# Rotary embedding in a two-layer encoder kernel: the halves of each head exchanged by DMAs instead of by ScalarE

## The chip, the core and the metric

One core of one Trainium2 chip runs the whole program. The metric is the device time of one execution in microseconds; the kernel before took 1051.72 us (median of 3 runs, 1051.58 to 1052.19).

## The reference

A trunk of two layers works on 512 tokens of width 1024, all in fp32. Each layer makes one combined input projection, feeds three parallel mixers (attention, a gated MLP over positions, a linear recurrence), gates and merges them, projects and adds the residual. The change touches only the rotary embedding of the attention's q (8 heads of 64) and k (2 heads of 64):

```python
def rope(x, positions):
    hd = x.shape[-1]
    inv_freq = ROPE_THETA ** (-jnp.arange(0, hd, 2, dtype=jnp.float32) / hd)
    ang = positions.astype(jnp.float32)[..., None] * inv_freq
    cos = jnp.cos(ang)[:, :, None, :]
    sin = jnp.sin(ang)[:, :, None, :]
    x1, x2 = x32[..., : hd // 2], x32[..., hd // 2:]
    out = jnp.concatenate([x1 * cos - x2 * sin, x2 * cos + x1 * sin], axis=-1)
...
        qa = rope(a_q.reshape(b_, s_, A_HEADS, A_HEAD_DIM), positions)
        ka = rope(a_k.reshape(b_, s_, A_KV_HEADS, A_HEAD_DIM), positions)
```

The second product needs, beside each half of a head, the other half.

## The kernel before

Projected values lie with features on the 128 partitions and the 512 tokens along the row, so a projected tile of 128 features holds two heads of 64, and exchanging the halves of a head means moving 32 partitions past 32 others: partitions 0-31 with 32-63, and 64-95 with 96-127.

The weights come in **units** of 256 columns (128 for k and v), and a unit is worked off in one or two **jobs** of 128 columns. Each job is a chain of 24 matmuls on TensorE (three products of 128x512 for each of eight slices of the depth, L420 to L422), because both factors are split into a high and a low part. The order is written out by hand. Jobs 0 and 1 are unit 0 and jobs 2 and 3 unit 1 (q), job 4 is unit 2 (k), job 5 is unit 3 (v), and jobs 6 and 7 are unit 4.

For each unit, SyncE (SP) loads `w_raw` (three buffers, so the load of unit u waits for the end of unit u-3, L355 and L356); ScalarE copies it to `w_hi` (L730); GpSimd computes the first half of `w_lo` = `w_raw` - `w_hi` (L966) and VectorE the second half (L1190). TensorE starts a job of a new unit when both halves of its `w_lo` are there (`claim`).

Every engine walks through the same job numbers, with its own list of things to do at each. What bears on the rotary embedding, r being the tile (0 to 3 for q, 4 for k):

- ScalarE empties the projected tile from PSUM: four copies of 32 partitions into `q_halves_swapped` (L746, L747), and one of 128 into `q_raw` (L748). There are three buffers of each. Tiles 0, 1 and 2 are emptied after `w_hi` of unit 2, tile 3 after `w_hi` of unit 3, tile 4 after `w_hi` of unit 4.
- VectorE makes four operations for each tile (L1200 to L1203): `q_raw` by cos, `q_halves_swapped` by sin, the sum, and the product with the norm. Its list is: `w_lo` of unit 2, tiles 0, 1 and 2, `w_lo` of unit 3, tile 3, `w_lo` of unit 4, tile 4, `w_lo` of unit 5. The dependence of each item on what comes ahead of it is the order of the queue alone.
- At the start of a layer SP first sends the side loads of that layer (`sp_w_rows`, `ln_g`, `ln_b`, `sp_b_rows`, `small`, L346 to L353), then its loads of units 3, 4, 5 and on.

The loop runs twice, once for each layer, with the same code.

Of the kernel before, what the change touches and what calls it, by code (L numbers as in the profile page):

```python
# [24 lines left out]
P = 128  # L25
KT = D // P
TB = T // P
A_HEADS, HD = 8, 64
# [43 lines left out]
WB, RB = 2, 3  # L72
# [23 lines left out]
def build(nc, x, positions, w_in, b_merge, w_branch, w_out, norm_g, final_g, attn_sinks, sp_w, sp_b,  # L96
# [3 lines left out]
    ACT = mybir.ActivationFunctionType  # L100
# [5 lines left out]
    with ctx:  # L106
# [8 lines left out]
        def at(name, shape, offset, dt=f32):  # L115
            return nc.alloc_sbuf_tensor_at(name, shape, dt, offset=offset)
# [40 lines left out]
        QS = at("q_halves_swapped", [P, 3, T], base[0] - 8 * KB)  # L157
# [8 lines left out]
        QR = at("q_raw", [P, 3, T], r_sg)  # L166
# [49 lines left out]
        def sem(name):  # L216
            return ctx.enter_context(nc.semaphore(name))
# [4 lines left out]
        def lsem(name):  # L222
            layer_sems.append(sem(name))
            return layer_sems[-1]
# [12 lines left out]
        vec_step, act_step, pool_step = lsem("vec_step"), lsem("act_step"), lsem("pool_step")  # L237
        vecs_ready = lsem("vecs_ready")
        rope_done, k_swapped = lsem("rope_done"), lsem("k_swapped")
        scores_done, negmax_ready, exp_done = lsem("scores_done"), lsem("negmax_ready"), lsem("exp_done")  # L240
        probs_ready, pT_done, pT_evac, pv_done = lsem("probs_ready"), lsem("pT_done"), lsem("pT_evac"), lsem("pv_done")
        oa_evac, first_zero = lsem("oa_evac"), lsem("first_zero")
# [37 lines left out]
        def bank_of(n):  # L280

            return M[n] if n < 2 else PJ[n % NJP]

        def evacuated(eng, n):

            which, value = EVAC_NO[n]
            eng.wait_ge(act_evac if which == "a" else vec_evac, value)


        def unit_load(layer, u):  # L290
            kind, i = UNITS[u]

            def w(col, n):
                return w_in[layer, :, col:col + n].rearrange("(k p) c -> p k c", p=P)

            buf = RAW[:, u % RB, :].rearrange("p (k c) -> p k c", c=UC)
            if kind == "mix":
                p, n = divmod(i, 3)
                rows = w_branch[layer, n, :, p * UC:(p + 1) * UC]
                return (buf[:, 0:4, :], rows.rearrange("(k p) c -> p k c", p=P))  # L300
            if kind == "out":
                return (buf, w_out[layer, :, i * UC:(i + 1) * UC].rearrange("(k p) c -> p k c", p=P))
            if kind in ("k", "v"):
                return (buf[:, :, 0:P], w(AK if kind == "k" else AV, P))
            if kind == "merge":
                p, n = divmod(i, 3)
                return (buf, w(MG + n * D + p * UC, UC))
            c0 = {"q": AQ, "ag": AG, "cf": CF, "cq": CQ, "ci": CI, "bv": BV, "bu": BU, "bg": BG, "cg": CG}[kind]
            return (buf, w(c0 + i * UC, UC))
# [11 lines left out]
        def load_weights(eng, layer, u):  # L321

            eng.dma_start(*unit_load(layer, u)).then_inc(first_in[u], 16)
# [8 lines left out]
        @block.sync  # L332
        def _(sp):
            sp.dma_start(CST[:, :], consts[:, :]).then_inc(cst_in, 16)
            for j in range(KT // 2):
                c = slice(2 * j * P, 2 * (j + 1) * P)
                sp.dma_start(XTOK[:, :, c], x[0, :, c].rearrange("(b p) d -> p b d", p=P)).then_inc(x_in[j], 16)
                if j == 1:
                    load_weights(sp, 0, 0)
            for u in range(1, RB):  # L340
                load_weights(sp, 0, u)
            sp.wait_ge(p_trig, 1)
            with sp.Fori(0, DEPTH) as layer:
                sp.wait_ge(layer_go, layer + 1)
                sp.sem_inc(layer_seen, 1)
                sp.dma_start(SPW[:, :, :], sp_w[layer].rearrange("g t s -> t g s")).then_inc(side_in, 16)  # L346
                sp.dma_start(LNG[:, :], sp_ln_g[layer].partition_broadcast(P)).then_inc(side_in, 16)
                sp.dma_start(LNB[:, :], sp_ln_b[layer].partition_broadcast(P)).then_inc(side_in, 16)
                for g in range(2):
                    sp.dma_start(SPB[g * HD:(g + 1) * HD, :, :],  # L350
                                 sp_b[layer].rearrange("(c g) t -> g c t", g=2)[g].partition_broadcast(HD))\
                      .then_inc(side_in, 16)
                sp.dma_start(SK, attn_sinks[layer].partition_broadcast(P)).then_inc(side_in, 16)  # L353
                for u in range(RB, NU):
                    sp.wait_ge(pj_done, JOBS_TO[u - RB])  # L355
                    sp.dma_start(*unit_load(layer, u)).then_inc(raw_in[u % RB], 16)  # L356

                for u in range(RB):
                    sp.wait_ge(pj_done, JOBS_TO[NU - RB + u])
                    load_weights(sp, DEPTH - 1, u)  # L360
                sp.drain().then_inc(layer_done, 1)
            sp.wait_ge(xg_lo, (DEPTH + 1) * KT)
            sp.dma_start(FGB[:, :], final_g.partition_broadcast(P)).then_inc(fg_in, 16)
            for n in E_OUT:
                half, tb = divmod(n, TB)
                c = slice(half * T, (half + 1) * T)

                if n in E_POOL:
                    sp.wait_ge(e_evac_pool, E_POOL.index(n) + 1)
                else:  # L370
                    sp.wait_ge(e_evac, E_VEC.index(n) + 1)
                sp.dma_start(out[0, tb * P:(tb + 1) * P, c], OUT[:, tb, c]).then_inc(out_sent, 16)
            sp.wait_ge(out_sent, 16 * 2 * TB)
# [301 lines left out]
        def _(act):  # L675
# [57 lines left out]
            def evac(n):  # L733
                u, t = JOBS[n]
                kind, i = UNITS[u]
                src = bank_of(n)[:, :]
                done = act_evac
                if kind in BY_VECTOR:
                    return
                act.wait_ge(pj_done, n + 1)  # L740
                if kind in ("q", "k"):
                    if n >= 3:
                        act.wait_ge(rope_done, n - 2)
                    for a in range(0, P, HD):
                        b, c = a + HD // 2, a + HD
                        act.activation(QS[a:b, n % 3, :], src[b:c], ACT.Copy)  # L746
                        act.activation(QS[b:c, n % 3, :], src[a:b], ACT.Copy)  # L747
                    act.activation(QR[:, n % 3, :], src, ACT.Copy).then_inc(done, 1)  # L748
                elif kind == "v":
                    act.activation(VF[:, :], src, ACT.Copy).then_inc(done, 1)  # L750
                else:
                    if kind == "bv" and i == 0 and t == 0:
                        act.wait_ge(scores_done, A_HEADS // 2)
                    dst, fn = (VC, ACT.Copy) if kind == "ci" else (GV, ACT.Gelu_apprx_tanh)
                    for b in range(2):
                        tb = 2 * t + b
                        last = act.activation(dst[:, tb, i * UC:(i + 1) * UC], src[:, b * UC:(b + 1) * UC], fn,
                                              scale=RT[:, tb:tb + 1])
                    last.then_inc(done, 1)
# [283 lines left out]
        def _(dve):  # L1043
            steps = [0]

            def chained(ins):

                steps[0] += 1
                ins.then_inc(vec_step, 1)
                dve.wait_ge(vec_step, steps[0])  # L1050
# [142 lines left out]
            def rope(r):  # L1193
                evacuated(dve, r)
                if r >= 1:
                    dve.wait_ge(rope_done, r)
                else:
                    dve.wait_ge(rstd_ready, 1)
                dst = QP[:, r, :] if r < 4 else KP[:, :]
                dve.tensor_tensor(out=R1[:, :], in0=QR[:, r % 3, :], in1=COS[:, :], op=ALU.mult)  # L1200
                chained(dve.tensor_tensor(out=R2[:, :], in0=QS[:, r % 3, :], in1=SIN[:, :], op=ALU.mult))
                chained(dve.tensor_tensor(out=R1[:, :], in0=R1[:, :], in1=R2[:, :], op=ALU.add))
                dve.tensor_tensor(out=dst, in0=R1[:, :], in1=RS[:, :], op=ALU.mult).then_inc(rope_done, 1)  # L1203
# [244 lines left out]
            for r, n in enumerate(ROPE_AT):  # L1448
                phase[n].append((rope, r))
# [93 lines left out]
```

## Time and profile before

| | us |
|---|---|
| median of 3 runs | 1051.72 |
| profiled execution | 1051.19 |
| its span, first to last instruction | 1049.4 |
| TensorE busy | 1018.5 |
| VectorE busy | 659.9 |
| ScalarE busy | 521.4 |
| GpSimd busy | 310.7 |

The span is the time between the first and the last instruction of the profiled execution; 1.8 us of its time lie outside. The busy time of TensorE is that of a pipelined engine: a matmul is shown with 0.39 us, and the next one starts 0.23 us after it. Times within the program are counted from the span's start; the first pass of the rotary embedding lies at 45 to 70 us, the second at 548 to 573 us.

### The profile page before, as it was taken

To read this page: it belongs to the slowest core of one execution; us is meant where nothing else is said; L and a number is where in the kernel's file an instruction comes from. 1 tells how busy PE (TensorE), PEld (TensorE's weight loads), DVE (VectorE), ACT (ScalarE), POOL (GpSimd) and SP (SyncE) were. 2 spreads that over 40 slices of the span, in tenths; PEclk is the share of its full clock that TensorE was granted. 3 is DMA by queue.
4 is the path that set the end of the run, shared out by engine and by line. 5 is a ranking of instruction groups with operands and counts; after the bars stand their busy time and mean duration, and the time that the engine had idled before them with its cause. 6 is when DMAs were issued, how large, how long until landed. Compare 5 with 4: busy or idle time off the path is not lost.

```text
span 1049.4 us, 15656 instructions
## 1 busy us (share of the span) xinstructions
PE 1018.5 (97%) x6397; PEld 857.7 (82%) x6397; DVE 659.9 (63%) x847; ACT 521.4 (50%) x796; POOL 310.7 (30%) x160
## 2 busy tenths in 40 slices
PE   4899999999999999999999999999999999999996
PEld 3689899888888888888887889988887888888885
DVE  5777894899644353544638679579974354453655
ACT  5667665676452232232447666577546222232333
POOL 3331111532432332323212111163243132332322
PEclk8899999999999999999999999999999999999998
DMA  6242222212132332323334222122212232332324
GB/s 195 71 129 74 80 82 81 70 52 81 61 101 81 101 110 91 101 82 120 114 100 121 81 82 82 45 77 82 81 61 69 94 119 81 101 99 91 132 81 160
DMA packets 98540, 97.41 MB, mean 93 GB/s; under 512 B 2320, under 2 KB 96736, under 8 KB 98464
## 3 DMA queue, kind: packets, MB, share of 16 engines
q1 hardware_dynamic: 98256, 96.06, 29.3%
q8 instruction: 52, 0.85, 0.3%
q0 software_dynamic: 80, 0.26, 0.2%
q14 instruction: 24, 0.20, 0.1%
q10 hardware_dynamic: 128, 0.04, 0.0%
HBM read 94.26 MB, written 2.10 MB: 92 GB/s over the span
## 4 chain that ended last, share of the span: by engine, by line
PE 94%; DVE 3%; issue 1%; ACT 1%; DMA 1%; POOL 0%; ACTq 0%; DVEq 0%; POOLq 0%
PE pj L420 28%; PE pj L422 28%; PE pj L421 28%; PE mx L549 2%; DVE sum_sq L1108 1%; PE mx L512 1%; PE mx L609 1%; PE mx L489 1%; PE mx L577 1%; PE mx L497 1%; PE mx L587 1%; DMA pos_int<-in_positions 1%; PE mx L580 1%; PE mx L567 1%; DVE w_lo L1099 0%
## 5 line engine op out<-in xcount | busy, mean ns | idle before, releaser
L966 POOL TENSOR_TENSOR w_lo<-w_raw,w_hi 128x1024 fp32r<-128x1024 f32 (+1 forms) x98 | 213.2, 2175 | 596.9 <-ACT w_hi L730 544.5
L420 PE MATMUL pj<-h_hi,w_hi 128*128 128x512 f32 x832 | 330.2, 397 | 1.6 <-issue 1.6
L422 PE MATMUL pj<-h_hi,w_lo 128*128 128x512 f32 x832 | 324.8, 390 | 0.0
L421 PE MATMUL pj<-h_lo,w_hi 128*128 128x512 f32 x832 | 324.7, 390 | 0.0
L730 ACT ACTIVATE w_hi<-w_raw 128x1024 fp32r<-128x1024 f32 (+1 forms) x184 | 160.6, 922 | 166.6 <-PE pj L422 164.8
L1190 DVE TENSOR_TENSOR w_lo<-w_raw,w_hi 128x1024 fp32r<-128x1024 f32 (+1 forms) x92 | 159.9, 1738 | 59.5 <-ACT w_hi L730 59.2
L420 PEld LDWEIGHTS pj<-h_hi,w_hi 128*128 128x128 f32 x832 | 156.8, 188 | 37.0 <-issue 5.1
L422 PEld LDWEIGHTS pj<-h_hi,w_lo 128*128 128x128 f32 x832 | 156.6, 188 | 33.1
L421 PEld LDWEIGHTS pj<-h_lo,w_hi 128*128 128x128 f32 x832 | 156.9, 189 | 32.4 <-issue 1.0
L1161 DVE TENSOR_TENSOR merge_gate<-pj,rstd 128x512 f32<-128x512 f32 x48 | 33.2, 691 | 161.1 <-PE pj L422 161.1
L786 ACT ACTIVATE merge_gate<-merge_gate,small 128x512 f32<-128x512 f32 x48 | 34.3, 715 | 99.5 <-DVE merge_gate L1161 99.4
L420 PE MATMUL pj<-branch_hi,w_hi 128*128 128x512 f32 x192 | 74.7, 389 | 0.0
L421 PE MATMUL pj<-branch_lo,w_hi 128*128 128x512 f32 x192 | 74.7, 389 | 0.0
L422 PE MATMUL pj<-branch_hi,w_lo 128*128 128x512 f32 x192 | 74.7, 389 | 0.0
L420 PE MATMUL pj<-w_hi,h_hi 128*128 128x256 f32 x256 | 73.9, 289 | 0.0
L421 PE MATMUL pj<-w_lo,h_hi 128*128 128x256 f32 x256 | 72.4, 283 | 0.0
L422 PE MATMUL pj<-w_hi,h_lo 128*128 128x256 f32 x256 | 72.3, 283 | 0.0
L966 POOL TENSOR_TENSOR branch_lo<-full,branch_hi 128x512 fp32r<-128x512 f32 x24 | 36.0, 1500 | 95.4 <-ACT branch_hi L873 81.9
L420 PE MATMUL pj<-y_hi,w_hi 128*128 128x512 f32 x128 | 50.0, 390 | 0.8 <-DVE product L1175 0.8
L422 PE MATMUL pj<-y_hi,w_lo 128*128 128x512 f32 x128 | 49.8, 389 | 0.0
L421 PE MATMUL pj<-y_lo,w_hi 128*128 128x512 f32 x128 | 49.8, 389 | 0.0
L420 PEld LDWEIGHTS pj<-w_hi,h_hi 128*128 128x128 f32 x256 | 49.0, 191 | 0.7
(221 smaller groups left out, 1507.4 us busy)
## 6 DMA issues: line engine op xcount, KB each, us to landing
w_raw<-in_w_in SPq DMA_DIRECT2D x62, 1024.0 KB, 5.5
w_raw<-in_w_branch SPq DMA_DIRECT2D x24, 512.0 KB, 3.4
w_raw<-in_w_out SPq DMA_DIRECT2D x8, 1024.0 KB, 4.9
w_raw<-in_w_in SPq DMA_DIRECT2D x5, 512.0 KB, 4.5
x_tokens<-in_x SPq DMA_DIRECT2D x4, 512.0 KB, 9.3
out<-out_tokens SPq DMA_DIRECT2D x8, 256.0 KB, 2.6
sp_w_rows<-in_sp_w SPq DMA_DIRECT2D x2, 512.0 KB, 3.9
ln_g<-in_sp_ln_g SPq DMA_DIRECT2D x2, 256.0 KB, 4.4
```

Source lines behind the costliest of these rows:

```text
L420: pe.matmul(bank, wh, ah, start=first, stop=False)
L421: pe.matmul(bank, wh, al, start=False, stop=False)
L422: return pe.matmul(bank, wl, ah, start=False, stop=final)
L489: last = pe.matmul(M[half][rows, cols], QP[d, j, queries], keys[d, held], start=True, stop=True)
L497: last = pe.transpose(M[half][:, tb * P:(tb + 1) * P], PR[:, half, tb, :], ID)
L512: last = pe.matmul(M[2][o, q0:q0 + 64], values[:, tb, v], PT[:, half, q0:q0 + 64], start=True, stop=True)
L549: last = pe.matmul(bank[half * 64:half * 64 + 64, hb * 32:(hb + 1) * 32], blk, upper, start=True, stop=True)
L730: act.activation(part(WHI[:, u % WB, :], u, half), part(RAW[:, u % RB, :], u, half), ACT.Copy)\
L786: act.activation(GM[:, i % 2, t, :], GM[:, i % 2, t, :], ACT.Sigmoid, bias=bm[:, c:c + 1])\
L966: return pool.tensor_tensor(out=dst, in0=full, in1=hi.bitcast(f32), op=ALU.subtract)
L1161: dve.tensor_tensor(out=GM[:, i % 2, t, :], in0=src, in1=RS[:, :], op=ALU.mult)\
L1190: dve.tensor_tensor(out=part(WLO[:, u % RB, :], u, 1), in0=part(RAW[:, u % RB, :], u, 1), in1=part(WHI[:, u % WB, :], u, 1).bitcast(f32), ...
```

## The change

ScalarE no longer writes `q_halves_swapped`. It makes the one copy into `q_raw`, and SP moves the halves from `q_raw` to `q_halves_swapped` by four DMAs of 32 partitions by 2 KB (64 KB each) for each tile. SP does this for tiles 0 and 1 behind the load of unit 3, for tiles 2 and 3 behind the load of unit 4, and for tile 4 behind the load of unit 5. It waits for ScalarE's copy of the tile first. VectorE waits for all four DMAs of a tile (64 counts on the semaphore of that buffer) before the first of its four operations.

```diff
+        qs_in = [lsem(f"qs_in{b}") for b in range(3)]
...
+            def swap_halves(n):
+                evacuated(sp, n)
+                for a in range(0, P, HD):
+                    b, c = a + HD // 2, a + HD
+                    sp.dma_start(QS[a:b, n % 3, :], QR[b:c, n % 3, :]).then_inc(qs_in[n % 3], 16)
+                    sp.dma_start(QS[b:c, n % 3, :], QR[a:b, n % 3, :]).then_inc(qs_in[n % 3], 16)
...
                 for u in range(RB, NU):
                     sp.wait_ge(pj_done, JOBS_TO[u - RB])
                     sp.dma_start(*unit_load(layer, u)).then_inc(raw_in[u % RB], 16)
+                    for n in {RB: (0, 1), RB + 1: (2, 3), RB + 2: (4,)}.get(u, ()):
+                        swap_halves(n)
...
                     if n >= 3:
                         act.wait_ge(rope_done, n - 2)
-                    for a in range(0, P, HD):
-                        b, c = a + HD // 2, a + HD
-                        act.activation(QS[a:b, n % 3, :], src[b:c], ACT.Copy)
-                        act.activation(QS[b:c, n % 3, :], src[a:b], ACT.Copy)
                     act.activation(QR[:, n % 3, :], src, ACT.Copy).then_inc(done, 1)
...
                 else:
                     dve.wait_ge(rstd_ready, 1)
+                dve.wait_ge(qs_in[r % 3], 64 * (r // 3 + 1))
                 dst = QP[:, r, :] if r < 4 else KP[:, :]
```

SP's queue before, at the start of a layer (the last side load, then the loads of units 3 and 4; `pj_done` counts finished jobs):

```order
L353 DMA small<-in_attn_sinks 128x8
L356 ISA [waits pj_done]
L356 DMA w_raw<-in_w_in 128x8x128
L356 ISA [waits pj_done]
L356 DMA w_raw<-in_w_in 128x8x256
```

The same place of SP's queue now, from the load of unit 3 on (`act_evac` counts the tiles that ScalarE has emptied):

```order
L364 DMA w_raw<-in_w_in 128x8x128
L348 DMA q_halves_swapped<-q_raw 32x512 [waits act_evac]
L349 DMA q_halves_swapped<-q_raw 32x512
...
L364 ISA [waits pj_done]
L364 DMA w_raw<-in_w_in 128x8x256
L348 DMA q_halves_swapped<-q_raw 32x512 [waits act_evac]
```

Eight DMAs, those of tiles 0 and 1, now stand between the loads of units 3 and 4, and the eight of tiles 2 and 3 behind the load of unit 4.

VectorE's queue before, at tile 2 (the third of the five), and what follows it, `w_lo` of unit 3:

```order
L1200 TENSOR_TENSOR rope_cos<-q_raw,cos 128x512 [waits rope_done,act_evac]
L1201 TENSOR_TENSOR rope_sin<-q_halves_swapped,sin 128x512
L1202 TENSOR_TENSOR rope_cos<-rope_cos,rope_sin 128x512 [waits vec_step]
L1203 TENSOR_TENSOR q_rot<-rope_cos,rstd 128x512 [waits vec_step]
L1190 TENSOR_TENSOR w_lo<-w_raw,w_hi 128x4x128 [waits w_hi]
```

The same place now, in the numbering of the changed kernel (`qs_in2` counts the DMAs into the third buffer of `q_halves_swapped`):

```order
L1207 TENSOR_TENSOR rope_cos<-q_raw,cos 128x512 [waits qs_in2,rope_done,act_evac]
L1208 TENSOR_TENSOR rope_sin<-q_halves_swapped,sin 128x512
L1209 TENSOR_TENSOR rope_cos<-rope_cos,rope_sin 128x512 [waits vec_step]
L1210 TENSOR_TENSOR q_rot<-rope_cos,rstd 128x512 [waits vec_step]
L1196 TENSOR_TENSOR w_lo<-w_raw,w_hi 128x4x128 [waits w_hi]
```

No instruction of VectorE moved; the first operation of a tile has one more semaphore to wait for.

## Rows read from the trace of the kernel before

**Rows 1.** Page, busy time: engine, us, share of the span, instructions.

```profile
PE 1018.5 (97%) x6397; PEld 857.7 (82%) x6397; DVE 659.9 (63%) x847; ACT 521.4 (50%) x796; POOL 310.7 (30%) x160
```

**Rows 2.** Waits of TensorE: us in total, times, longest us.

```profile
PE mx L643 <- DVE sum_sq L1108: 4.3, 1, 4.3
```

**Rows 3.** Timeline of TensorE, second layer, end of job 4: start, us, instruction.

```profile
560.40 0.39 PE L422 MATMUL pj<-h_hi,w_lo 128*128 128x512 f32 x1
562.27 0.47 PE L420 MATMUL pj<-h_hi,w_hi 128*128 128x512 f32 x1 [1.49 <-issue]
```

**Rows 4.** Timeline of VectorE, second layer, tile 2 and `w_lo` of unit 3.

```profile
557.71 0.69 DVE L1200 TENSOR_TENSOR rope_cos<-q_raw,cos 128x512 f32<-128x512 f32 x1 [0.28 <-ACT q_raw L748]
558.32 1.80 DVE L1201 TENSOR_TENSOR rope_sin<-q_halves_swapped,sin 128x512 f32<-128x512 f32 x1
...
561.49 0.68 DVE L1190 TENSOR_TENSOR w_lo<-w_raw,w_hi 128x512 fp32r<-128x512 f32 x1
```

**Rows 5.** The tile `q_halves_swapped`: ns min/median/max, first and last start.

```profile
L746 ACT ACTIVATE q_halves_swapped<-pj x12: 590/592/593, 51.6 to 564.9; 32x512 f32<-32x512 f32 x12
```

**Rows 6.** Timeline of TensorE, first layer, end of job 4 and start of job 5.

```profile
59.35 0.39 PE L422 MATMUL pj<-h_hi,w_lo 128*128 128x512 f32 x1
59.58 0.39 PE L420 MATMUL pj<-h_hi,w_hi 128*128 128x512 f32 x1
```

**Rows 7.** Timeline of SP: program start, and loads of units 3 and 4.

```profile
1.21 0.96 SPq L337 DMA_DIRECT2D x_tokens<-in_x  x2
...
48.72 0.38 SPq L356 DMA_DIRECT2D w_raw<-in_w_in  x1
...
54.46 0.38 SPq L356 DMA_DIRECT2D w_raw<-in_w_in  x1
...
555.51 0.38 SPq L356 DMA_DIRECT2D w_raw<-in_w_in  x1
```

**Rows 8.** DMA issues: count, KB each, median us from issue to landing.

```profile
w_raw<-in_w_in SPq DMA_DIRECT2D x62, 1024.0 KB, 5.5
...
w_raw<-in_w_in SPq DMA_DIRECT2D x5, 512.0 KB, 4.5
...
consts<-in_consts SPq DMA_DIRECT2D x1, 96.0 KB, 2.1
small<-in_attn_sinks SPq DMA_DIRECT2D x2, 4.0 KB, 3.3
```

**Rows 9.** Timeline of ScalarE: `w_hi` of unit 4; first copy of tile 0.

```profile
60.05 2.01 ACT L730 ACTIVATE w_hi<-w_raw 128x1024 fp32r<-128x1024 f32 x2 [1.15 <-DMA w_raw<-in_w_in]
...
548.60 0.59 ACT L746 ACTIVATE q_halves_swapped<-mx 32x512 f32<-32x512 f32 x1
```

**Rows 10.** Timeline of VectorE, first layer: tile 0, and the end of tile 4.

```profile
48.54 0.69 DVE L1200 TENSOR_TENSOR rope_cos<-q_raw,cos 128x512 f32<-128x512 f32 x1 [1.67 <-ACT q_raw L748]
...
50.60 0.69 DVE L1203 TENSOR_TENSOR q_rot<-rope_cos,rstd 128x512 f32<-128x512 f32 x1
...
67.18 2.77 DVE L1203 TENSOR_TENSOR k_rot<-rope_cos,rstd 128x512 f32<-128x512 f32 x1
```

**Rows 11.** Timeline of GpSimd, first layer: `w_lo` of units 4 and 5.

```profile
61.19 2.75 POOL L966 TENSOR_TENSOR w_lo<-w_raw,w_hi 128x1024 fp32r<-128x1024 f32 x1 [4.13 <-ACT w_hi L730]
66.84 2.56 POOL L966 TENSOR_TENSOR w_lo<-w_raw,w_hi 128x1024 fp32r<-128x1024 f32 x1 [2.91 <-ACT w_hi L730]
```

**Rows 12.** Stretches: busy us (instructions) by engine, PEclk, DMA share, GB/s.

```profile
38.70:45.40 6.70, 6.70 (x20) 5.32 (x19) 4.69 (x17) 3.92 (x7) 0.36 (x1) 0.50 0.06 14
...
57.50:59.00 1.50, 1.50 (x8) 1.23 (x8) 1.47 (x4) 1.38 (x3) 0.00 (x0) 1.00 1.04 365
```

**Rows 13.** Timeline of TensorE, first layer, in job 2.

```profile
41.10 0.77 PE L420 MATMUL pj<-h_hi,w_hi 128*128 128x512 f32 x1
...
43.81 0.63 PE L420 MATMUL pj<-h_hi,w_hi 128*128 128x512 f32 x1
44.23 0.63 PE L421 MATMUL pj<-h_lo,w_hi 128*128 128x512 f32 x1
```

## The prediction, made before the changed kernel ran

> **What bounds the kernel now.** I read the busy times first: TensorE is busy for 1018.5 us of a span of 1049.4, ScalarE for half of it [rows 1]. So work taken off ScalarE is worth something only where TensorE waits for ScalarE's chain, and an added wait costs something wherever TensorE waits for it. The waits of TensorE come next. The longest by name lies at program start, 4.3 us for the sums of squares ahead of L643 [rows 2], and has nothing to do with this change. One gap does. In the second layer job 4 gives out its last matmul at 560.40, and the first of job 5 starts at 562.27 after 1.49 us of idling [rows 3]; job 5 is the first of unit 3, so it wants that unit's `w_lo`. VectorE's timeline shows why it is late: `w_lo` of unit 3 stands behind tile 2 of the rotary embedding, whose first operation starts at 557.71 on the release by ScalarE's copy and whose second takes 1.80 us in place of 0.69; so `w_lo` runs at 561.49 to 562.17, and TensorE starts 0.1 us later [rows 4]. In the first layer there is no such gap: job 5 starts at 59.58, on the beat [rows 6]. The program therefore hangs, at this place, on when tile 2 is done on VectorE.
>
> **What is removed.** Forty copies of 0.59 us on ScalarE (twelve in the row shown, and three more groups of 12, 8 and 8 with the same duration) [rows 5]: 23.6 us of busy time. Behind them nothing but the gap of 1.49 us waited for long, so the most that this part can bring is about 1.6 us.
>
> **What is added.** Twenty DMAs a layer of 64 KB each, and with them a new way from the projected tile to VectorE: copy by ScalarE, issue by SP, transfer, landing. The issue costs about 0.48 us a DMA (two in 0.96) [rows 7], so four of them take 1.9 us. How long an SBUF-to-SBUF transfer of 64 KB takes no row shows. The nearest are 2.1 us for 96 KB with nothing ahead, and 3.3 us for 4 KB behind other side loads in SP's queue [rows 8]; that the smaller one takes longer says that a DMA waits for what SP issued ahead of it. That decides the case, because the DMAs of tile 2 stand right behind the load of unit 4, 1024 KB. This load is issued at 54.46 and 555.51 [rows 7]. In the first layer ScalarE starts on its data at 60.05, the moment they land [rows 9]; in the second it lands at about 555.51 + 5.5 = 561.0 [rows 7, 8]. The four swaps of tile 2 are issued before that (from 54.9 to 56.7 in the first layer) and follow the load's last bytes: 256 KB at 365 GB/s [rows 12] is 0.7 us, which I take; the bounds are 0 behind the load, and 3.3 us behind it (the row of the 4 KB load). So tile 2 is ready at 60.75 and at 561.7, in the second layer 4 us behind its old start of 557.71 [rows 4].
>
> The Trainium skill's page "DMA: Bandwidth & Descriptors", section "Anatomy of one DMA — SWDGE (gpsimd) path", gives a DMA a fixed cost of about 2.0 us and a further part of its bytes over 436 GB/s, counted from its issue. By that rule alone a swap of 64 KB would land some 2.15 us after its issue, an estimate from the page, and the sum would be that of the third case below. The 3.3 us of the 4 KB load disagree with it, since that load is queued.
>
> **From tile 2 to TensorE.** The four operations take 48.54 to 50.60 + 0.69, that is 2.75 us [rows 10]. A second thing falls into them. GpSimd computes its half of `w_lo` of unit 4 as soon as ScalarE has half of `w_hi`, at 61.19 in the first layer [rows 11], and by the same steps (561.0, plus 1.0 for half of the 2.01 us [rows 9]) at about 562.1 in the second. While such a GpSimd operation runs, one VectorE operation stretches to its end: 2.77 us instead of 0.69 at 67.18, beside GpSimd at 66.84 [rows 10, 11]. That is 2.1 us more, and it now hits tile 2. Then come 0.7 us for `w_lo` of unit 3, which stands behind, and 0.1 to TensorE [rows 3, 4].
>
> - First layer: 60.75 + 2.75 + 2.1 + 0.7 + 0.1 = 66.4. Job 5 started at 59.58 [rows 6]: **+6.8 us**.
> - Second layer: 561.7 + 2.75 + 2.1 + 0.7 + 0.1 = 567.35. Job 5 started at 562.27 [rows 3]: **+5.1 us**, the old gap of 1.49 being part of what is lost again.
>
> Everything behind (tile 3, `w_lo` of unit 4, tile 4) has more room: from 66.4 VectorE needs 2.75 us for tile 3 and about 1.4 for `w_lo` of unit 4 (twice the 0.7 of the half-sized unit 3), and job 5 takes 24 matmuls at 0.23 us [rows 6], 5.5 us. So I cost it at nothing; without that cover tile 3 would add its 2.75 us. SP's load of unit 5 stands behind the eight swaps of tiles 2 and 3, which can't all be issued before about 59; that load waits for the end of job 4 anyway (59.6), so nothing is late there. ScalarE's `w_hi` of unit 4 waits behind its copy of tile 3, which needs tile 0 done; that lies before 60 as reckoned below. TensorE has hardly another gap in the rest of the layer, so nothing gives the loss back.
>
> **The clock.** TensorE idle for over 6 us is new. The nearest row is the idle of 4.3 us ahead of L643 [rows 2]: after it the granted clock is 0.50, the lower level (1.2 GHz), from 38.70 to 45.40 [rows 12], and the matmuls of job 2, begun at 41.10, come 0.42 us apart instead of 0.23 [rows 6, 13]. From 41.10 to 45.40 half of 4.3 us was lost, 2.2 us. Bounds: nothing (the gap of 1.49 us in [rows 3] was followed by no such stretch), and half of the 6.7 us of that stretch, 3.4 us. I take 2.2 us for each layer, **+4.4 us**, since the new gaps are longer than the one that brought the fall.
>
> **Sum.** 6.8 + 5.1 + 4.4 = 16.3 us. The profiled execution took 1051.19 us, the median is 0.5 us above it: 1051.7 + 16.3 = 1068.0 us, 1.6% slower.
>
> **The other cases.**
>
> - *The gaps come, the clock holds.* For it: a gap of 1.49 us left the pace as it was. Against it: the fall after 4.3 us. 1051.7 + 11.9 = 1063.6 us.
> - *The swaps do not queue behind the load* and land 2.1 us after their issue, as the 96 KB did. The loss then comes from the three tiles in a row. First layer: the swaps of tile 0 go out behind the load of unit 3 (48.72 + 0.38), the fourth at 50.5, landing at 52.6; three tiles 8.25 us, 1.0 beside GpSimd's half of `w_lo` of unit 3 (1.1 in the second layer's 1.80 us [rows 4]), so 61.85; by then GpSimd holds VectorE from 61.19 on for 2.1; with 0.8 to TensorE that is 64.75, +5.2. Second layer: tile 0 is copied at 549.2 (0.6 behind the start of the old copies [rows 9]), the fourth swap goes out at 550.6 and lands at 552.7; the same steps give 562.75, or 564.85 if GpSimd comes first: +0.5 to +2.6. With one fall of the clock: 1051.7 + 6.7 + 2.2 = 1060.6 us (1057.4 with neither clock nor GpSimd). Against it: the 4 KB load's 3.3 us. This also shows that in the first layer the queue is not the only cause: with 512 KB of unit 3 ahead of them (4.5 us from 48.72 [rows 8], plus 0.7) the swaps of tile 0 land at 53.9, and three tiles one after another end at 63.1 at the earliest.
> - *The transfers cost more.* Each tile lands 3.3 us behind the load, not 0.7, as the 4 KB load did: 2 x 2.6 us more, 1073.2 us.
> - *Not slower.* The transfers land within 0.5 us of their issue, whatever stands ahead. Then tile 0 is ready at 51.0 and 551.1, three tiles with GpSimd's 1.0 and the 0.8 to TensorE end at 61.05 and 561.15: +1.5 and -1.1 us, 1052.1 us. From there down it would be a gain. Against it: no landing in the rows is under 2.1 us.
>
> **Chances.** Forecast 0.50 (its own range 1065 to 1071, by a swap of 0 to 1.5 us behind the load and a clock cost of 1.5 to 3 us); clock holds 0.13; no queueing 0.14; dearer transfers 0.18; not slower 0.05. From 1058 to 1074 lie all but the last case, the low end of the third and the tail of the fourth, some 0.15 in all. A difference under 0.2% (2.1 us) can hardly be told from none here; the last case gives 0.03 for no change and 0.02 for faster, and all the others lie above: 0.95 slower.
>
> **What would show it.** In the profile after, L746 and L747 are gone from ScalarE and its busy time is near 498 us. VectorE's first operation of tile 2 waits for a DMA into `q_halves_swapped` and starts near 60.8 and 561.7. One of its four operations is stretched to 2 us or more. The first matmul of job 5 starts near 66.4 and 567.3, with 6.6 us of idling ahead of it, and a stretch at clock 0.5 follows each. I am wrong if tile 2 lands well ahead of the load of unit 4, if job 5 starts within 2 us of its old time, if the pace behind the gap stays at 0.23 us, or if another job waits.

## The result: 1068.5 us, 1.7% slower, and the profile after

The changed kernel takes 1068.52 us (median of 5 runs, 1068.30 to 1069.21), the kernel before beside it 1051.58 us (5 runs, 1050.73 to 1052.19). The ratio is 1.0166, with an interval of 1.0155 to 1.0177: 16.9 us more, where 16.3 were forecast. The profiled execution took 1068.98 us, its span is 1067.2.

The page's busy times, answering to [rows 1]:

```profile
PE 1024.9 (96%) x6397; PEld 862.7 (81%) x6397; DVE 658.8 (62%) x847; ACT 497.2 (47%) x756; POOL 310.2 (29%) x160
```

By this row alone the change did what it says: ScalarE has 40 instructions and 24.2 us less, and TensorE the same 6397. That TensorE is busy for 6.4 us more with the same matmuls is the first sign that some of them ran at the lower clock. The waits say where the rest is. Of TensorE (us in total, times, longest us):

```profile
PE pj L430 <- issue: 15.3, 2, 7.8
```

(`issue` means that the profile names no releaser for them; VectorE's timeline below shows what they wait for) and of VectorE:

```profile
DVE rope_cos L1207 <- DMA q_halves_swapped<-q_raw: 14.9, 4, 7.8
```

TensorE has two new waits of this kind, one in each layer. Its timeline shows them between jobs 4 and 5, where [rows 3] and [rows 6] stand before:

```profile
59.85 0.39 PE L432 MATMUL pj<-h_hi,w_lo 128*128 128x512 f32 x1
67.78 0.76 PE L430 MATMUL pj<-h_hi,w_hi 128*128 128x512 f32 x1 [7.54 <-issue]
68.34 0.63 PE L431 MATMUL pj<-h_lo,w_hi 128*128 128x512 f32 x1
68.77 0.63 PE L432 MATMUL pj<-h_hi,w_lo 128*128 128x512 f32 x1
...
571.12 0.39 PE L432 MATMUL pj<-h_hi,w_lo 128*128 128x512 f32 x1
579.27 0.77 PE L430 MATMUL pj<-h_hi,w_hi 128*128 128x512 f32 x1 [7.77 <-issue]
```

The gaps are 7.54 us where there was none, and 7.77 where there was 1.49. Behind a gap the matmuls come 0.43 us apart, not 0.23. VectorE's timeline, answering to [rows 4] and [rows 10], holds the whole way to the gap; shown are the first operation of tile 0, the last of tile 1, the head of tile 2, and `w_lo` of unit 3, for the first layer and then for the second:

```profile
54.80 0.69 DVE L1207 TENSOR_TENSOR rope_cos<-q_raw,cos 128x512 f32<-128x512 f32 x1 [7.81 <-DMA q_halves_swapped<-q_raw]
...
60.66 0.69 DVE L1210 TENSOR_TENSOR q_rot<-rope_cos,rstd 128x512 f32<-128x512 f32 x1
62.18 0.69 DVE L1207 TENSOR_TENSOR rope_cos<-q_raw,cos 128x512 f32<-128x512 f32 x1 [0.82 <-DMA q_halves_swapped<-q_raw]
62.79 2.83 DVE L1208 TENSOR_TENSOR rope_sin<-q_halves_swapped,sin 128x512 f32<-128x512 f32 x1
...
66.99 0.69 DVE L1196 TENSOR_TENSOR w_lo<-w_raw,w_hi 128x512 fp32r<-128x512 f32 x1
...
563.80 0.69 DVE L1207 TENSOR_TENSOR rope_cos<-q_raw,cos 128x512 f32<-128x512 f32 x1 [3.12 <-DMA q_halves_swapped<-q_raw]
...
569.79 0.69 DVE L1210 TENSOR_TENSOR q_rot<-rope_cos,rstd 128x512 f32<-128x512 f32 x1
573.68 2.83 DVE L1207 TENSOR_TENSOR rope_cos<-q_raw,cos 128x512 f32<-128x512 f32 x1 [3.20 <-DMA q_halves_swapped<-q_raw]
...
578.49 0.68 DVE L1196 TENSOR_TENSOR w_lo<-w_raw,w_hi 128x512 fp32r<-128x512 f32 x1
```

Read the bracket of tile 2's first row in either layer. In the second, VectorE has been idle for 3.20 us when the DMAs of tile 2 land; in the first for only 0.82 us, since tile 1 has just ended. So the two gaps are of like size, but not of the same make. This comes back below. GpSimd's half of `w_lo` of unit 4, in the first layer, stands beside the operation of tile 2 that takes 2.83 us:

```profile
62.31 2.76 POOL L972 TENSOR_TENSOR w_lo<-w_raw,w_hi 128x1024 fp32r<-128x1024 f32 x1 [5.07 <-ACT w_hi L740]
```

SP's timeline shows what tile 2's DMAs stand behind: the load of unit 4, and in the first layer the first swap of tile 2; the fourth is issued at 57.30.

```profile
54.97 0.38 SPq L364 DMA_DIRECT2D w_raw<-in_w_in  x1
55.40 0.59 SPq L348 DMA_DIRECT2D q_halves_swapped<-q_raw  x1
...
566.24 0.39 SPq L364 DMA_DIRECT2D w_raw<-in_w_in  x1
```

ScalarE starts on that load's data, as in [rows 9], when they land:

```profile
61.18 2.00 ACT L740 ACTIVATE w_hi<-w_raw 128x1024 fp32r<-128x1024 f32 x2 [1.97 <-DMA w_raw<-in_w_in]
...
572.49 2.00 ACT L740 ACTIVATE w_hi<-w_raw 128x1024 fp32r<-128x1024 f32 x2 [4.69 <-DMA w_raw<-in_w_in]
```

So the load takes 6.2 us (61.18 - 54.97, and 572.49 - 566.24) where [rows 8] has 5.5, and tile 2 starts 1.0 and 1.2 us behind it. The view of the tile `q_halves_swapped`, on issue (ns, min/median/max) and landing:

```profile
L349 SPq DMA_DIRECT2D q_halves_swapped<-q_raw x20: 584/591/599, 49.6 to 576.8; - x20
...
DMA to landing us min/median/max: 2.0/3.0/5.6
```

Last, the stretches at the lower clock (busy us and instructions by engine, in the order PE, PEld, DVE, ACT, POOL, then clock, DMA share, GB/s):

```profile
63.50:73.74 10.24, 5.96 (x14) 4.74 (x15) 10.04 (x13) 0.17 (x1) 1.57 (x1) 0.50 0.40 123
575.50:582.33 6.83, 3.06 (x7) 2.51 (x8) 6.69 (x10) 0.00 (x0) 0.47 (x1) 0.50 0.35 106
```

TensorE worked in them for 5.96 and 3.06 us at half pace, which costs 3.0 + 1.5 = 4.5 us.

**Where the 17 us are.** Gaps 7.54 + 7.77 - 1.49 = 13.8; clock 4.5; together 18.3. About 0.7 us come back elsewhere: two waits of TensorE for VectorE's gate product much later in the layers (0.41 us before) are 0.14 now, and one of 0.16 ahead of job 6 is gone. That gives 17.6, where the medians differ by 16.9. From the end of job 4 in the first layer to TensorE's last matmul the traces have 981.0 us before and 998.3 after, 17.3 more.

### The profile page after: what moved, and what is told of

Its sections match the earlier page's. It is cut to its first block, busy times and chain, and to the rows that moved or that the text cites. A ratio compares the mean times of both kernels' runs of the same rounds, so it can differ in the third digit from the quotient of the medians.

```text
span 1067.2 us, 15656 instructions
## 1 busy us (share of the span) xinstructions
PE 1024.9 (96%) x6397; PEld 862.7 (81%) x6397; DVE 658.8 (62%) x847; ACT 497.2 (47%) x756; POOL 310.2 (29%) x160
## 4 chain that ended last, share of the span: by engine, by line
PE 93%; DVE 3%; DMA 2%; issue 1%; ACT 1%; POOL 1%; ACTq 0%; DVEq 0%; SPq 0%; POOLq 0%
PE pj L430 28%; PE pj L431 27%; PE pj L432 27%; PE mx L559 2%; DMA w_raw<-in_w_in 1%; DVE sum_sq L1114 1%; PE mx L522 1%; PE mx L619 1%; PE mx L499 1%; PE mx L587 1%; PE mx L507 1%; PE mx L597 1%; DMA pos_int<-in_positions 1%; PE mx L590 1%; PE mx L577 1%
```

## The experiments

All times are medians. The kernel before, run beside them, took 1051.07 us (11 runs: the first, second, third and fourth experiments), 1051.40 (22 runs: the next four) and 1051.35 (15 runs: the last).

**1. What the relief of ScalarE is worth by itself.** No copies, no DMAs, no wait; the second product reads `q_raw`. The exchange of the halves is left out.

```diff
-                    for n in {RB: (0, 1), RB + 1: (2, 3), RB + 2: (4,)}.get(u, ()):
-                        swap_halves(n)
...
-                dve.wait_ge(qs_in[r % 3], 64 * (r // 3 + 1))
...
-                ... in0=QS[:, r % 3, :], in1=SIN[:, :], op=ALU.mult))
+                ... in0=QR[:, r % 3, :], in1=SIN[:, :], op=ALU.mult))
```

> The changed kernel without the DMAs and without the wait for them; VectorE multiplies q_raw by sin in place of q_halves_swapped, so the exchange of the halves is left out of the computation. It has only what the change removes: forty copies of 0.59 us on ScalarE. My theory: these are worth the gap of 1.49 us ahead of job 5 in the second layer and nothing more, so 1050.0 us, 1.6 us under the kernel before, and no idle of TensorE ahead of job 5 in either layer. Rival: ScalarE's time counts in more places than that gap, then 4 us or more under the kernel before. Rival: it counts nowhere, because w_lo of unit 3 is late for another reason, then no difference and the gap stays.

Measured: 1048.16 us, ratio 0.9970 (0.9958 to 0.9981), 2.9 us less. TensorE goes from job 4 to job 5 on the beat in the second layer too; no wait stands between the two rows:

```profile
559.59 0.39 PE L430 MATMUL pj<-h_hi,w_lo 128*128 128x512 f32 x1
559.82 0.39 PE L428 MATMUL pj<-h_hi,w_hi 128*128 128x512 f32 x1
```

The gain is larger than forecast. The gap of 1.49 is gone, and the three small waits named above (0.7 us), which the prediction did not count; that makes 2.2; 0.7 us stay without a name (the interval of the gain is 2.0 to 4.4 us). Nothing of the loss comes from the removal of the copies; all of it comes from the DMAs and the wait for them.

**2. Tile 2's DMAs ahead of the load of unit 4.**

```diff
-                    for n in {RB: (0, 1), RB + 1: (2, 3), RB + 2: (4,)}.get(u, ()):
+                    for n in {RB: (0, 1, 2), RB + 1: (3,), RB + 2: (4,)}.get(u, ()):
```

> The four DMAs of tile 2 stand ahead of the load of unit 4 in SP's queue instead of behind it. My theory: tile 2 no longer queues behind 1024 KB; its DMAs land about 1.5 to 2 us behind their issue, near 57.5 us in the first layer and 569.5 in the second, and are no longer what tile 2 waits for. In the second layer tile 2 then starts when tile 1 is done (570.5), w_lo of unit 3 is done at 573.9 and the gap of 7.8 us ahead of job 5 shrinks to about 2.5, with little or no fall of the clock; in the first layer tiles 0 and 1 (first started at 54.8) and GpSimd's operation still hold it, and the gap of 7.5 us shrinks by 0.5 to 3. In all 1059 to 1063 us. Rival: an exchange takes its time by itself, whatever stands ahead of it in the queue, and the load of unit 4 is only made later: 1068.5 us or more.

Measured: 1062.88 us, ratio 1.0108 (1.0093 to 1.0124). VectorE's timeline, end of tile 1 and tile 2 in the first layer, then the same in the second:

```profile
61.01 0.69 DVE L1210 TENSOR_TENSOR q_rot<-rope_cos,rstd 128x512 f32<-128x512 f32 x1
61.79 0.69 DVE L1207 TENSOR_TENSOR rope_cos<-q_raw,cos 128x512 f32<-128x512 f32 x1
...
568.20 0.69 DVE L1210 TENSOR_TENSOR q_rot<-rope_cos,rstd 128x512 f32<-128x512 f32 x1
568.98 0.69 DVE L1207 TENSOR_TENSOR rope_cos<-q_raw,cos 128x512 f32<-128x512 f32 x1
```

Tile 2 no longer waits for a DMA in either layer. In the second layer it ends before GpSimd takes its turn, and the gap falls from 7.77 to 2.52 us. In the first it starts at 61.79 in place of 62.18 (0.9 us sooner counted from the end of job 4, whose last matmul starts at 60.41 in this trace and at 59.85 in the changed kernel's), because tiles 0 and 1 end that late, and the gap is still 6.46. So the place behind the load explains the second layer, and in the first only what is left of 7.54 above 6.46. There the likely cause is tile 0, whose DMAs stand behind the side loads and the load of unit 3: three tiles that start at 55 cannot be done ahead of GpSimd. Experiment 5 tests this.

**3. GpSimd off tile 2.** GpSimd's half of `w_lo` of unit 4 waits until VectorE has done `w_lo` of unit 3.

```diff
+                if u == 4:
+                    pool.wait_ge(w_lo_vec, 2)
```

> GpSimd's half of w_lo of unit 4 waits until VectorE has done its half of unit 3, so that it can't run beside tile 2. My theory: the operation of tile 2 that took 2.8 us takes 0.7 again, and job 5 starts 2.1 us earlier in each layer: 4.2 us less, 1064.3 us, a little less still if the clock falls for a shorter time. GpSimd's operation then runs beside tile 3, which has room. Rival: VectorE's operation is not held by GpSimd's but by something else that happens at that time (the landing of the load, ScalarE's copies): it stays at 2.8 us and the time at 1068.5.

Measured: 1065.55 us, ratio 1.0133 (1.0118 to 1.0149), 3.0 us below the changed kernel. VectorE in the first layer: `w_lo` of unit 3, and the second operation of tile 3:

```profile
65.12 0.68 DVE L1198 TENSOR_TENSOR w_lo<-w_raw,w_hi 128x512 fp32r<-128x512 f32 x1
...
66.33 2.85 DVE L1210 TENSOR_TENSOR rope_sin<-q_halves_swapped,sin 128x512 f32<-128x512 f32 x1
```

GpSimd's operation stands beside that last row:

```profile
65.95 2.68 POOL L972 TENSOR_TENSOR w_lo<-w_raw,w_hi 128x1024 fp32r<-128x1024 f32 x1 [8.42 <-DVE w_lo L1198]
```

The long operation of 2.85 us moved along with GpSimd from tile 2 to tile 3, and the gaps shrank to 5.23 and 5.85, by 2.3 and 1.9 us. Of these 4.2 us the time shows only 3.0: the stretches at the lower clock now hold 10.1 us of TensorE's work and not 9.0, which costs 0.5 us, and job 4 of the first layer, ahead of anything that the edit touches, ends 0.4 us later in this trace. So the term of 2.1 us a layer is real, and that tile 3 now bears it costs nothing, as forecast for what lies behind.

**4. The gap filled with idle work.** After job 4 TensorE runs 28 matmuls into a bank that nobody reads.

```diff
+                    if n == 4:
+                        for _ in range(28):
+                            pe.matmul(M[2][:, :], HH[:, 0, 0:P], HH[:, 1, :], start=True, stop=True)
```

> Behind job 4 TensorE makes 28 more matmuls of 128x512, 6.4 us of them, into a PSUM bank that nothing reads then; they fill most of the gaps of 7.5 and 7.8 us and cost nothing as long as the gaps are longer. My theory: the gaps stay, but the granted clock no longer falls behind them, which gives back the 3.0 and 1.5 us that job 5 lost at half the clock: 1064.0 us. Rival: the clock's fall costs nothing because job 5 would have waited anyway: 1068.5 us. Rival: the clock falls for another reason than the idling, then it falls here too: 1068.5 us.

Measured: 1064.51 us, ratio 1.0124 (1.0108 to 1.0139), 4.0 us below the changed kernel. The stretch around job 5 in the first layer, in the columns of the stretches above:

```profile
47.40:75.40 28.00, 26.41 (x117) 21.52 (x116) 18.17 (x22) 5.82 (x9) 4.21 (x2) 1.00 0.63 164
```

Waits of 1.58 and 1.29 us are left behind the filling, and job 5 starts about as late behind job 4 as in the changed kernel, but the clock stays at 1.00. The clock's share is therefore about 4 us; the rest of the loss is the wait itself.

**5. Everything ahead.** Experiment 2, and the six side loads of a layer moved behind tile 4's DMAs (VectorE's use of the last of them goes one job later).

```diff
-                sp.dma_start(SPW[:, :, :], sp_w[layer].rearrange("g t s -> t g s")).then_inc(side_in, 16)
...
+                    for n in {RB: (0, 1, 2), RB + 1: (3,), RB + 2: (4,)}.get(u, ()):
+                        swap_halves(n)
+                    if u == RB + 2:
+                        sp.dma_start(SPW[:, :, :], sp_w[layer].rearrange("g t s -> t g s")).then_inc(side_in, 16)
...
```

> As the run with tile 2's DMAs ahead of the load of unit 4, and the six side loads of a layer moved from the front of SP's queue to behind the DMAs of tile 4 (VectorE takes up the sinks one job later). My theory: in the first layer the long wait for tile 0 (7.8 us) was the side loads and the load of unit 3 ahead of its DMAs; with these out of the way tile 0 starts at about 50.5 us instead of 54.8, the three tiles and GpSimd's operations are done near 59.5, and the gap ahead of job 5 is under 1 us, so that the clock stays up there. The second layer has no such queue and keeps its gap of 2.5 us: near 1054 us in all. Rival: the transfers themselves, four issues and a landing, are what tile 0 waits for: then the first layer's gap stays over 5 us and the time at 1062 us.

Measured: 1056.03 us, ratio 1.0039 (1.0026 to 1.0052). VectorE in the first layer: tile 0, `w_lo` of unit 3, tile 3's first two operations, `w_lo` of unit 4:

```profile
50.26 0.69 DVE L1208 TENSOR_TENSOR rope_cos<-q_raw,cos 128x512 f32<-128x512 f32 x1 [3.17 <-DMA q_halves_swapped<-q_raw]
...
59.51 0.68 DVE L1197 TENSOR_TENSOR w_lo<-w_raw,w_hi 128x512 fp32r<-128x512 f32 x1
61.95 0.69 DVE L1208 TENSOR_TENSOR rope_cos<-q_raw,cos 128x512 f32<-128x512 f32 x1 [1.76 <-DMA q_halves_swapped<-q_raw]
62.56 2.88 DVE L1209 TENSOR_TENSOR rope_sin<-q_halves_swapped,sin 128x512 f32<-128x512 f32 x1
...
66.82 1.22 DVE L1197 TENSOR_TENSOR w_lo<-w_raw,w_hi 128x1024 fp32r<-128x1024 f32 x1
```

With tile 0 at 50.26 instead of 54.80 the wait at job 5 of the first layer is gone, so the late tile 0 was its cause. The load of unit 3 still stands ahead of tile 0's DMAs, but SP issues it at 43.67 and not at 48.29; the last of the four DMAs goes out at 48.15 and not at 50.87, and VectorE starts 2.1 us behind it and not 3.9. So of the 4.5 us, 2.7 are SP's queue of issues and 1.8 the landing. The time is 2 us above what I expected: the wait has gone one job further: `w_lo` of unit 4 stands behind tile 3, which waits for a DMA and meets GpSimd, and TensorE idles for 2.14 us ahead of job 6 (1.85 in the second layer, beside 2.52 at job 5). The clock does not fall after any of them. The three gaps make 6.5 us; the kernel lies 7.9 above experiment 1, so some 1.4 us stay without a name.

**6. The swaps issued by ScalarE, behind its own copy.** If the order in SP's queue were what delays tile 2, another queue would free it.

```diff
-                    for n in {RB: (0, 1), RB + 1: (2, 3), RB + 2: (4,)}.get(u, ()):
-                        swap_halves(n)
...
+                    evacuated(act, n)
+                    for a in range(0, P, HD):
+                        b, c = a + HD // 2, a + HD
+                        act.dma_start(QS[a:b, n % 3, :], QR[b:c, n % 3, :]).then_inc(qs_in[n % 3], 16)
+                        act.dma_start(QS[b:c, n % 3, :], QR[a:b, n % 3, :]).then_inc(qs_in[n % 3], 16)
```

> The four DMAs of a tile are issued by ScalarE right behind its copy, on its own queue, instead of by SP. My theory: they no longer stand behind SP's loads, so a tile lands about 2 us behind its last issue, but ScalarE pays 0.6 us for each issue, as much as for each copy that was removed. Tiles 0, 1 and 2 then land near 50.5, 53.7 and 57 us in the first layer, the gap ahead of job 5 is about 1 us there and 3 to 4 in the second, whose start is set by ScalarE: 1054 to 1058 us. Rival: the 16 transfer engines are shared and a DMA waits for the bytes of the load whichever queue it comes from: then tile 2 still lands with unit 4's load, and the time is 1066 us or more.

Measured: 1066.88 us, ratio 1.0148 (1.0133 to 1.0164), gaps of 5.76 and 7.27 us: my expectation missed, and the time is the rival's. Its reason, tile 2 landing with the load of unit 4, holds in the second layer. ScalarE issues the first and last of tile 2's four DMAs, and starts on the load of unit 4 when that lands:

```profile
562.98 0.56 ACTq L756 DMA_DIRECT2D q_halves_swapped<-q_raw  x1
...
564.84 0.61 ACTq L757 DMA_DIRECT2D q_halves_swapped<-q_raw  x1
...
570.13 2.00 ACT L738 ACTIVATE w_hi<-w_raw 128x1024 fp32r<-128x1024 f32 x2 [2.62 <-DMA w_raw<-in_w_in]
```

SP issues that load at 563.13, and VectorE starts tile 2 when its DMAs land:

```profile
563.13 0.38 SPq L364 DMA_DIRECT2D w_raw<-in_w_in  x1
```

```profile
570.20 0.69 DVE L1210 TENSOR_TENSOR rope_cos<-q_raw,cos 128x512 f32<-128x512 f32 x1 [3.65 <-DMA q_halves_swapped<-q_raw]
```

The swaps stand in a queue of their own, the first ahead of the load, and still land with it, 5.4 us after the last issue (570.20 - 564.84). Nothing of SP's queue is ahead of them, and still the load's bytes went first: its queue moved 0.68 MB from 566 to 568 us and theirs 0.05; from 568 to 569 theirs moved 0.21 and the load's 0.02. The Trainium skill, page "DMA: Bandwidth & Descriptors", section "Issuing engines are not separate DMA queues", says that transfers issued by any engine run on the same DMA engines and interleave. The trace agrees that another issuing engine is no way round the load; the interleaving was uneven here, 0.05 MB against 0.68.

In the first layer tile 2 does not wait for a DMA at all. There tile 0 lands 5.3 us after its last issue (51.97 - 46.68), while SP's side loads and the load of unit 3 are under way; tiles 1 and 2 follow late, GpSimd stretches the last operation of tile 2 to 2.72 us, and the gap is 5.76. Besides, ScalarE gains no time this way: its four issues take 2.5 us a tile (562.98 to 565.45), where the four copies took 2.4.

**7. Only VectorE's list, with ScalarE's copies kept.** In the kernel before, `w_lo` of unit 3 goes ahead of tile 2 and that of unit 4 ahead of tile 3.

```diff
-ROPE_AT = (2, 3, 3, 4, 5)
+ROPE_AT = (2, 3, 4, 5, 5)
```

> The kernel before, with VectorE's list changed alone: w_lo of unit 3 stands ahead of tile 2 and w_lo of unit 4 ahead of tile 3. My theory: the only gap of the kernel before that hangs on the rotary embedding is that of 1.49 us ahead of job 5 in the second layer, and it comes from the order of VectorE's queue; it goes: 1.5 to 2.5 us faster, about as much as taking the copies off ScalarE altogether. Rival: ScalarE's copies make w_hi of unit 3 late, whatever VectorE does first: then the gap stays and the time does not change.

Measured: 1048.77 us, ratio 0.9975 (0.9966 to 0.9984). VectorE in the second layer, `w_lo` of unit 3, which tile 2 used to precede:

```profile
558.17 1.36 DVE L1190 TENSOR_TENSOR w_lo<-w_raw,w_hi 128x512 fp32r<-128x512 f32 x1 [1.32 <-ACT w_hi L730]
```

`w_lo` ends at 559.5 and not at 562.2, and the gap of 1.49 us is gone with no engine relieved. The time fell by 2.6 us; the other 1.1 have no name, and the interval of the gain is 1.7 to 3.6. This is the fastest kernel of the study that computes everything; it beats both kernels.

**8. Experiments 5 and 7 together,** that is the edit of experiment 5 and this one:

```diff
-ROPE_AT = (2, 3, 3, 4, 5)
+ROPE_AT = (2, 3, 4, 5, 5)
```

> The run with all DMAs ahead of the loads, and in addition VectorE's list changed as in the run on the kernel before: w_lo of unit 3 ahead of tile 2, w_lo of unit 4 ahead of tile 3. My theory: with the transfers out of the queue and w_lo of unit 3 no longer behind tile 2, no gap is left ahead of job 5 in either layer, and the change gives what it removes from ScalarE: 1048 to 1049 us, 2.5 us under the kernel before. Rival: the load of unit 4, made later by the DMAs ahead of it, holds w_lo of unit 4 and so job 6: a gap of 1 to 3 us there, 1051 to 1054 us.

Measured: 1050.35 us, ratio 0.9993 (0.9984 to 1.0002). One gap is left, 1.67 us ahead of job 6 in the second layer: 12 swaps now stand ahead of the load of unit 4 in SP's queue, the last is issued at 555.57, and the load goes out at 556.36 and lands at 562.76. With 1.67 us on top of experiment 1 the time would be 1049.8. The gap at job 5 is gone, as I expected, and the one that is left is the rival's; the time lies between the two ranges.

**9. The changed kernel, its DMAs untouched, with VectorE's list in another order.** Tile 0, `w_lo` of unit 3, tile 1, `w_lo` of unit 4, tiles 2 and 3, `w_lo` of unit 5, tile 4. ScalarE's copies of the rotated keys stay at job 7, where they were.

```diff
-ROPE_AT = (2, 3, 3, 4, 5)
+ROPE_AT = (2, 4, 5, 5, 6)
...
-            phase[ROPE_AT[4] + 2].append((swap_keys,))
+            phase[7].append((swap_keys,))
```

> The changed kernel with its DMAs where they are, but VectorE's list in another order: tile 0, the difference of unit 3, tile 1, the difference of unit 4, tiles 2 and 3, the difference of unit 5, tile 4. Theory (the DMAs cost time only because the difference of a unit stands behind the tiles that wait for them): in the first layer the difference of unit 3 runs right behind tile 0, by about 59.4, and in the second at about 568, both ahead of the end of job 4; no idling ahead of job 5, no fall of the clock, and 1048 to 1050 us, 0.997 to 0.999 of the time before. Rival (the transfers hold up more than that order, for instance job 6 through the stretched operation beside GpSimd, or ScalarE's later list): gaps of 1 to 3 us stay ahead of job 6 or later jobs, and 1051 to 1054 us.

Measured: 1051.61 us, ratio 1.0003 (0.9994 to 1.0012): of the 16.9 us, 0.3 are left. VectorE in the first layer: tile 0 still waits for its DMA, but `w_lo` of unit 3 follows it, and that of unit 4 waits only for ScalarE.

```profile
55.58 0.69 DVE L1207 TENSOR_TENSOR rope_cos<-q_raw,cos 128x512 f32<-128x512 f32 x1 [8.20 <-DMA q_halves_swapped<-q_raw]
...
59.34 0.68 DVE L1196 TENSOR_TENSOR w_lo<-w_raw,w_hi 128x512 fp32r<-128x512 f32 x1
...
63.62 2.58 DVE L1196 TENSOR_TENSOR w_lo<-w_raw,w_hi 128x1024 fp32r<-128x1024 f32 x1 [0.94 <-ACT w_hi L740]
```

There is no gap at job 5. The time is 1.6 us above the top of what I expected, and in the range of the rival, whose waits "ahead of job 6 or later jobs" are 0.2 us at job 6. The larger ones are of another kind, TensorE's first attention scores waiting for tile 4:

```profile
PE mx L499 <- ACT k_groups_swapped L777: 2.2, 2, 1.1
```

Tile 4, the keys, is now the last in the list, and 1.1 us late in each layer. So the transfers are about as slow as before (2.0 to 5.5 us from issue to landing) and cost little, once `w_lo` of unit 3 has only tile 0 ahead of it in the list and that of unit 4 only tile 1. How little depends on what one compares with. Reordering VectorE's list was worth 2.6 us without any DMAs (experiment 7, in another order), so beside the reordered kernel that keeps ScalarE's copies, 1048.77 us, this kernel is 2.8 slower; the waits for tile 4 are 2.2 of that.

## Why the prediction was right, and where it was not

The forecast, 1068.0 us, lies 0.5 below the median, and its mechanism carried it: the wait that bounds TensorE is `w_lo` of unit 3 behind tile 2 on VectorE. Experiment 9 shows it: with the DMAs untouched and VectorE's order changed, 16.9 us of loss became 0.3, while in the kernel before a reordering was worth only 2.6 (experiment 7). That the total is met within 0.5 us is partly luck, as the last line says. By its steps:

- *What bounds the kernel.* The longest wait by name at program start is not the 4.3 us for the sums of squares but one for the loads of the tokens, 8.2 us (`PE mx L387 <- DMA x_tokens<-in_x: 8.3, 2, 8.2`). Nothing in the forecast hangs on it.
- *Removed work.* ScalarE's busy time near 498: measured 497.2. That the relief is worth at most 1.6 us was too little: 2.9 in experiment 1, of which 0.7 are three small waits that the step did not look for, and 0.7 have no name.
- *Issue.* 0.48 us a DMA, from a row of another transfer [rows 7], against 0.59 and a pitch of 0.63. It moved no end at tile 2, since the load landed later than the issues.
- *Landing of tile 2.* This is the mis-sized term. Forecast: the load lands 5.5 to 5.6 us after its issue and tile 2 0.7 behind it, 6.2 to 6.3 us in all. Measured: 7.21 and 7.44 (62.18 - 54.97, 573.68 - 566.24). Of the excess of 0.9 and 1.2 us, 0.6 and 0.7 are the load, which is itself slower with swaps right behind it, and 0.3 and 0.5 the swaps behind it. (In experiment 2 the load of unit 4 takes 5.6 us in the first layer, where the next swap is issued 3.5 us behind it, and 6.2 in the second, where four follow at once.) The reason given, that a DMA waits for what SP issued ahead of it, is not the whole of it: in experiment 6 tile 2 landed with the load in the second layer from another queue. The Trainium skill, page "DMA: Bandwidth & Descriptors", section "Anatomy of one DMA — SWDGE (gpsimd) path", tells its fixed 2.0 us and bytes over 436 GB/s for DMAs issued by GpSimd; the estimate of 2.15 us from it comes near the swaps of SP with no load under way (2.0 us for tiles 0 and 1 of the second layer), and not those beside a load (5.0 to 5.6 for its tile 2).
- *From tile 2 to TensorE.* Forecast 5.65 us, measured 5.60 and 5.59, the stretched operation (2.83 us) included. Experiment 3 shows that part by itself.
- *The first layer's cause.* Here the step failed in part. The working took the queue behind the load as what holds tile 2. It does come last, but VectorE was free for it only 0.82 us earlier; put ahead of the load (experiment 2), tile 2 starts 0.9 us sooner behind job 4 and no more, because tiles 0 and 1 hold it. The prediction's case without queueing had this: a gap of 5.2 us in the first layer, 0.5 to 2.6 us more than before in the second, 1060.6 us. Experiment 2 comes near that case, with 6.5 us, 1.0 more than the old 1.49, and 1062.9 us, though tile 0's DMAs still queue in it. (That case's 1057.4 us, called without clock and GpSimd, still has GpSimd's 2.1 us in the first layer; without them its terms give 1055.3.)
- *Late by.* +6.8 and +5.1, 11.9 together; measured 7.5 and 6.3, 13.8. The difference of 1.9 us is the landing.
- *The clock.* +4.4; measured 4.5 in the trace and 4.0 by experiment 4. The split is not 2.2 and 2.2, but 3.0 and 1.5.
- *Nothing behind is late.* Right: no job behind job 5 waits, and 0.7 us came back that the sum did not have. With +1.9 and -0.7, the error of the sum is small because its misses partly cancel.

## What to carry to other kernels

Before moving work to DMAs to relieve an engine, ask what stands behind the consumer of the moved data in its own engine's queue: here the late input cost little by itself and much for the item that happened to be next. Tile 2's small transfers, issued beside a large load, landed with the load in the second layer from either queue that was tried, so either start such transfers well ahead or put nothing urgent behind their consumer. A gap behind which the clock falls costs more than its own length; here 4 us on top of 14.

## What the runs showed of the hardware that was not expected

- A 64 KB exchange inside SBUF lands 2.0 us after its issue at best, and up to 5.6 with a 1024 KB load in flight. Issuing it takes SP 0.59 us and ScalarE 0.61, more than SP's 0.38 for a load of 1024 KB.
- The granted clock fell after an idle of 2.52 us in experiment 2, and did not after one of the same length in experiment 5, nor after 2.14, 1.85, 1.67 and 1.58 us. TensorE was on the beat ahead of each. What decides this stays open. The row of experiment 2 behind its gap:

```profile
573.14:576.55 3.41, 3.41 (x9) 2.64 (x9) 3.28 (x2) 1.55 (x3) 2.85 (x1) 0.50 0.74 228
```
